# First stage of a pooling and state-space block: pooling size by size, a seven-place modulation ring, a first pass in thirds

**Profiler page.** The page is one execution under the profiler, slowest core; times in us unless marked ns, Lnnn a source line. Parts: engine busy times, 40 slices in busy tenths (PEclk is TensorE's granted clock), DMA queues, the critical chain, the costliest instruction groups (busy, mean ns, idle before and its releaser), DMA issues.

```text
span 843.7 us, 10019 instructions; the slowest of 8 cores (827.1 to 843.7 us)
## 1 busy us (share of the span) xinstructions
PE 642.8 (76%) x3752; PEld 432.7 (51%) x3752; DVE 489.7 (58%) x661; ACT 206.1 (24%) x405; POOL 363.2 (43%) x444
## 2 busy tenths in 40 slices
PE   2554487888989999997738169767875697989994
PEld 0010144555877788885415049634644594753441
DVE  6978596874514545443666597798389768000104
ACT  3560625352630110110001231102041322001011
POOL 1005674948685000003876199935787691000000
PEclk9985579999999999999859779797788677776998
DMA  8989888794248777749788877799788426744981
GB/s 221 324 214 280 271 266 258 254 263 159 74 100 244 199 217 221 218 120 167 211 241 244 236 182 196 169 216 235 182 183 218 160 66 201 280 137 113 335 293 50
DMA packets 85066, 173.37 MB, mean 205 GB/s; under 512 B 18549, under 2 KB 40309, under 8 KB 84121
## 3 DMA queue, kind: packets, MB, share of 16 engines
q1 hardware_dynamic: 53514, 139.49, 56.8%
q10 hardware_dynamic: 29952, 27.80, 13.8%
q0 software_dynamic: 1552, 5.44, 1.9%
HBM read 155.27 MB, written 13.24 MB: 200 GB/s over the span
## 4 chain that ended last, share of the span: by engine, by line
PE 53%; DMA 22%; DVE 8%; POOL 6%; SPq 4%; issue 4%; ACT 2%; ACTq 1%; DVEq 0%; POOLq 0%
PE ps L482 7%; PE ps L483 7%; PE ps L484 6%; PE ps L637 6%; DMA ada_buf<-in_ada_mod 4%; PE ps L586 4%; DMA w<-in_w_z 4%; DMA x_in<-in_xT 4%; PE ps L626 4%; PE ps L651 3%; DMA BT<-in_b_rows 3%; PE ps L598 3%; POOL hz L1472 3%; SPq L331 2%; PE ps L685 2%
## 5 line engine op out<-in xcount | busy, mean ns | idle before, releaser
L482 PE MATMUL ps<-h,w_hi 128*128 128x512 f32 (+1 forms) x384 | 143.8, 374 | 5.7 <-DVE w_lo L1146 5.5
L483 PE MATMUL ps<-h,w_hi 128*128 128x512 f32 (+1 forms) x384 | 139.6, 363 | 0.0
L484 PE MATMUL ps<-h,w_lo 128*128 128x512 f32 (+1 forms) x384 | 138.5, 361 | 0.0
L1548 POOL TENSOR_TENSOR TG<-BT,PT 128x512 f32<-128x512 f32 x32 | 43.8, 1368 | 200.1 <-DMA BT<-in_b_rows 197.0
L482 PEld LDWEIGHTS ps<-h,w_hi 128*128 128x128 f32 x384 | 74.0, 193 | 36.5 <-issue 21.4
L651 PE MATMUL ps<-X,E 128*128 128x160 f32 x256 | 49.2, 359 | 54.0 <-POOLq L1553 37.6
L586 PE MATMUL ps<-w,h_own 128*128 128x512 f32 x128 | 66.0, 662 | 27.6 <-DMA w<-in_w_z 27.6
L484 PEld LDWEIGHTS ps<-h,w_lo 128*128 128x128 f32 x384 | 74.0, 193 | 11.7
L483 PEld LDWEIGHTS ps<-h,w_hi 128*128 128x128 f32 x384 | 74.2, 193 | 10.5
L515 PE MATMUL ps<-ada_buf,cs 128*2 128x256 f32 x512 | 48.0, 475 | 40.7 <-DMA ada_buf<-in_ada_mod 34.9
L651 PEld LDWEIGHTS ps<-X,E 128*128 128x128 f32 x256 | 46.5, 236 | 60.9 <-issue 59.2
(11 more groups left out here) (246 smaller groups left out, 1236.6 us busy)
## 6 DMA issues: line engine op xcount, KB each, us to landing
ada_buf<-in_ada_mod SPq DMA_DIRECT2D x64, 512.0 KB, 6.9
gate_w<-in_ada_gate SPq DMA_DIRECT2D x32, 512.0 KB, 5.0
w<-in_w_z SPq DMA_DIRECT2D x32, 512.0 KB, 11.9
w<-in_out_w SPq DMA_DIRECT2D x32, 512.0 KB, 11.8
x_in<-in_xT SPq DMA_DIRECT2D x8, 1280.0 KB, 19.6
w<-in_w_pool SPq DMA_DIRECT2D x16, 512.0 KB, 10.5
w<-in_glu_w SPq DMA_DIRECT2D x16, 512.0 KB, 6.4
PT<-p_scr ACTq DMA_DIRECT2D x14, 512.0 KB
```

The costliest lines, as they stand in the source:

```text
L482: pe.matmul(dst, wh, ah, start=start, stop=False, skip_group_check=True)
L483: pe.matmul(dst, wh, al, start=False, stop=False, skip_group_check=True)
L484: return pe.matmul(dst, wl, ah, start=False, stop=stop, skip_group_check=True)
L1548: TT(t0, bt, pt[:, 0:1, :].broadcast_to([128, 2, GQ * 64]), ALU.mult)
```

**Timings so far.**

| what | us |
|---|---|
| median of 3 runs | 844.47 (843.46 to 850.47) |
| profiled execution, span of the slowest core | 843.7 |
| spans of the eight cores in it | 827.1 to 843.7 |
| TensorE busy | 642.8 (76%) |
| VectorE busy | 489.7 (58%) |
| GpSimd busy | 363.2 (43%) |
| ScalarE busy | 206.1 (24%) |
| data moved | 173.37 MB, mean 205 GB/s |

**Task.**

```python
shift, scale, gate = split(silu(c) @ ada_w + ada_b, 3)        # also for the context
h = rmsnorm(x, norm_g) * (1 + scale) + shift
proj = h @ in_w                                               # pool | ssm | z
# pooling mixer: 4 channel groups, centred box means of 2, 4, 8, 16 on the grid
pool_out = concat(((mean_w(u_g) - u_g) @ pool_w[g]) for w, g) * pool_scale
ssm_out  = glu(gelu(s5_forward(u_ssm) + s5_backward(u_ssm) + d * u_ssm))
x = x + gate * ((concat(pool_out, ssm_out) * silu(z)) @ out_w)
return rmsnorm(x, final_g)
```

**Change tried.**

- GpSimd pools the windows in the order 2, 4, 8, 16, each as soon as its vertical sums are there (`v_ready` counts windows), and VectorE's next vertical sum for a window waits only until GpSimd has read that pad (`pad_read`).
- `pdif` is cut into halves of two windows; four channel tiles (group 1) have a second home for them. The stores are issued by ScalarE behind its first h row of the group, no longer by GpSimd.
- The modulation ring has seven places for blocks 0 to 15, five for 16 to 47, four for 48 to 63; `ADA_AT` gives the place of each block.
- The first pass is laid one third of a row behind each block from 28 on (before: from 25 on, in three of four). 36 thirds, that is rows 0 to 11, then lie behind blocks, before it was rows 0 to 9.
- `spread_rms` comes behind block 4 (before 1), `turn_tables` behind block 6 (before 5); loads of the first pass's weights stand behind other blocks.

```diff
-        pdif = p1("pdif", [128, len(WINDOWS), 4, OWN])
+        pdif = [[p1(f"pdif0_{h}", [128, 2, 4, OWN]) for h in range(2)]]
...
+        ADA_ROWS = [KT - 4 + i for i in range(4)] + [8, 0, 1]
+        ada_buf = [nc.alloc_sbuf_tensor_at(f"ada_buf{i}", [128, 4, 256], f32, offset=hi_row(r)) for i, r in enumerate(ADA_ROWS)]
+        PD_AT = (0, 1, 0, 0)
+        pdif.append([in_row(9 + h)(f"pdif1_{h}", [128, 2, 4, OWN]) for h in range(2)])
-        STEP_N = 25
+        STEP_N = 28
+        for n in range(4 * KT):
+            room = range(7 if n < KT else 5 if n < 3 * KT else 4)
+            last = [max([m for m in range(n) if ADA_AT[m] == i], default=i - 8) for i in room]
+            i = min(room, key=lambda r: last[r])
+            ADA_AT.append(i)
+            ADA_TURN.append(ADA_AT.count(i))
+            ADA_HAD.append(last[i])
...
@@ SyncE
-            w1_at = {8: 0, 14: 1, 20: 2, 36: 3, 44: 4, 52: 5, 60: 6}
+            w1_at = {8: 0, 14: 1, 20: 2, 40: 3, 46: 4, 52: 5, 58: 6}
-                    if n >= 4:
-                        sp.wait_ge(sm("ada_used"), n - 3)
+                    if n == ADA_AT.index(4):
+                        sp.wait_ge(sm("lanes_laid"), 1)
+                    if n == ADA_AT.index(5):
+                        sp.wait_ge(sm("ss_done"), KT)
+                    if ADA_HAD[n] >= 0:
+                        sp.wait_ge(sm("ada_used"), ADA_HAD[n] + 1)
...
@@ TensorE
+            def first_pass(past):
+                if past == 0:
+                    pe.wait_ge(sm("rstd_evicted"), 1)
+                    pe.wait_ge(sm("pT_evicted"), 4)
+                if past >= 0:
+                    u_steps1(past // M1, past % M1)
                     if k == 0 and b > 0:
+                        first_pass(n - STEP_N)
                         pe.wait_ge(sm("mod_ready"), b)
-                    if n == 1:
+                    if n == 4:
                         spread_rms()
-                    if n == 5:
+                    if n == 6:
                         turn_tables()
-                    if past >= 0 and past % 4 < M1:
-                        u_steps1(past // 4, past % 4)
+                    if k > 0 or b == 0:
+                        first_pass(n - STEP_N)
...
@@ ScalarE, in the loop over the rows of h
+                    if k == 9:
+                        act.wait_ge(sm("pd_stored1"), 32)
...
+                    if k % 4 == 0:
+                        for h in range(2):
+                            act.dma_start(pd_scr[:, 2 * h:2 * h + 2, k:k + 4, :], pdif[PD_AT[b]][h][:, :, :, :]) \
+                                .then_inc(sm(f"pd_stored{PD_AT[b]}"), 16)
...
@@ VectorE, vertical(i) and the order of the calls
-                    dve.wait_ge(sm("pooled"), i)
+                def pad_free(j):
+                    if i > 0:
+                        dve.wait_ge(sm("pad_read"), len(WINDOWS) * (i - 1) + j + 1)
...
+                pad_free(0)
                 TT(summed(0, 1), own0, own1, ALU.add)
                 link(before(summed(0, 0), 1, own0))
+                dve.sem_inc(sm("v_ready"), 1)
...
             vertical(0)
             normalize(4, 8)
+            vertical(1)
             difference(0)
-            vertical(1)
...
@@ GpSimd
-            def store_differences(i):
-                gp.wait_ge(sm("dif_ready"), i + 1)
-                gp.dma_start(pd_scr[:, :, 4 * i:4 * i + 4, :], pdif[:, :, :, :]).then_inc(sm("pd_stored"), 16)
-
             for i in range(4):
-                gp.wait_ge(sm("v_ready"), i + 1)
-                if i > 0:
-                    gp.wait_ge(sm("pd_stored"), 16 * i)
-                for j, w in reversed(list(enumerate(WINDOWS))):
+                if i == 2:
+                    gp.wait_ge(sm("pd_stored0"), 32)
+                if i == 3:
+                    gp.wait_ge(sm("pd_stored0"), 32 * 2)
+                for j, w in enumerate(WINDOWS):
+                    gp.wait_ge(sm("v_ready"), len(WINDOWS) * i + j + 1)
...
+                        if d == 1:
+                            gp.sem_inc(sm("pad_read"), 1)
...
-                store_differences(i)
```

More of the change, by code:

```diff
@@ L124, in hybrid_block @@
         AS = [p1(f"AS{i}", [128, OC // 2 + 1, 2, SG]) for i in range(2)]
-        ada_buf = [nc.alloc_sbuf_tensor_at(f"ada_buf{i}", [128, 4, 256], f32, offset=hi_row(KT - 4 + i)) for i in range(4)]
+        ADA_ROWS = [KT - 4 + i for i in range(4)] + [8, 0, 1]
+        ada_buf = [nc.alloc_sbuf_tensor_at(f"ada_buf{i}", [128, 4, 256], f32, offset=hi_row(r)) for i, r in enumerate(ADA_ROWS)]
         rstd_bc = nc.alloc_sbuf_tensor_at("rstd_bc", [128, TOK], f32, offset=hi_row(11))
@@ L284, in hybrid_block, with pd_stored @@
         ADA = slice(0, 256)
+        ADA_AT, ADA_TURN, ADA_HAD = [], [], []
+        for n in range(4 * KT):
[5 more added lines that the diff above has]
+            ADA_HAD.append(last[i])
         U_DMAS = 16 * 2 * GQ
         Y_DMAS = 16 * L
+        def pd_stored(engine):
+            engine.wait_ge(sm("pd_stored0"), 32 * 3)
+            engine.wait_ge(sm("pd_stored1"), 32)
         def u_bank(m):
@@ L315, in _ @@
                     n = KT * b + k
-                    if n >= 4:
-                        sp.wait_ge(sm("ada_used"), n - 3)
-                    sp.dma_start(ada_buf[n % 4][:, :, :], a["ada_mod"][b, k]).then_inc(sm(f"ada_loaded{n % 4}"), 16)
+                    if n == ADA_AT.index(4):
[4 more added lines that the diff above has]
+                        sp.wait_ge(sm("ada_used"), ADA_HAD[n] + 1)
+                    sp.dma_start(ada_buf[ADA_AT[n]][:, :, :], a["ada_mod"][b, k]).then_inc(sm(f"ada_loaded{ADA_AT[n]}"), 16)
                     if n == 1:
@@ L349, in _ @@
                         if n == 0:
-                            sp.wait_ge(sm("pd_stored"), 16 * 4)
+                            pd_stored(sp)
                             sp.wait_ge(sm("u_stored1"), U_DMAS)
@@ L510, in _ @@
                     n = KT * b + k
-                    pe.wait_ge(sm(f"ada_loaded{n % 4}"), 16 * (n // 4 + 1))
                     if k == 0 and b > 0:
+                        first_pass(n - STEP_N)
                         pe.wait_ge(sm("mod_ready"), b)
+                    pe.wait_ge(sm(f"ada_loaded{ADA_AT[n]}"), 16 * ADA_TURN[n])
                     for q in range(4):
-                        mm = pe.matmul(ps[32 * q:32 * q + 2, 7, ADA], cs[:, k, :], ada_buf[n % 4][:, q, :],
+                        mm = pe.matmul(ps[32 * q:32 * q + 2, 7, ADA], cs[:, k, :], ada_buf[ADA_AT[n]][:, q, :],
                                        start=k == 0, stop=k == KT - 1)
                     mm.then_inc(sm("ada_used"), 1)
-                    if n == 1:
+                    if n == 4:
                         spread_rms()
-                    if n == 5:
+                    if n == 6:
                         turn_tables()
[L522 to L525, removed]
-                    if past >= 0 and past % 4 < M1:
-                        u_steps1(past // 4, past % 4)
+                    if k > 0 or b == 0:
+                        first_pass(n - STEP_N)
                 pe.wait_ge(sm("ada_row_ready"), 4 * (b + 1))
@@ L533, in _ @@
                 mm.then_inc(sm("mod_done"), 1)
-            for k in range((4 * KT - STEP_N + 3) // 4, KT):
-                for m in range(M1):
-                    u_steps1(k, m)
+            for past in range(4 * KT - STEP_N, M1 * KT):
+                first_pass(past)
             def gate_sum(c):
@@ L1152, in _ @@
             lanes()
+            dve.sem_inc(sm("lanes_laid"), 1)
             v, r, t = (nrm[n][:, :] for n in ("v", "r", "t"))
@@ L1167, in vertical @@
                 pad = pads
-                if i == 0:
-                    dve.wait_ge(sm("pads_zeroed"), 1)
-                else:
-                    dve.wait_ge(sm("pooled"), i)
+                def pad_free(j):
+                    if i == 0 and j == 0:
+                        dve.wait_ge(sm("pads_zeroed"), 1)
+                    if i > 0:
+                        dve.wait_ge(sm("pad_read"), len(WINDOWS) * (i - 1) + j + 1)
                 run = v_run[:, :, :]
@@ L1190, in vertical @@
                 own0, own1 = row(2 * NOTH), row(2 * NOTH + 1)
+                pad_free(0)
                 TT(summed(0, 1), own0, own1, ALU.add)
                 link(before(summed(0, 0), 1, own0))
+                dve.sem_inc(sm("v_ready"), 1)
                 link(before(run, 1, summed(0, 1)))
+                pad_free(1)
                 before(summed(1, 0), 2, run)
                 link(after(summed(1, 1), 0, run))
+                dve.sem_inc(sm("v_ready"), 1)
                 link(after(run, 0, summed(1, 0)))
@@ L1198, in vertical @@
                 link(after(run, 1, run))
+                pad_free(2)
                 before(summed(2, 0), 4, run)
                 link(after(summed(2, 1), 2, run))
+                dve.sem_inc(sm("v_ready"), 1)
                 link(after(run, 2, summed(2, 0)))
@@ L1205, in vertical @@
                     link(after(run, p, run))
```

(34 more changed lines are left out.)

**Forecast.** Transfers were taken to set the pace of the first 207 us; 6 to 8 us from the ring, 1 to 2 from earlier pooling and 1 to 2 behind the blocks summed to 8 to 12: 844.5 minus 10.5 is 834 us, range 824 to 845.

**Effect.** Change in run time: +1.0%.

| | before | after |
|---|---|---|
| median of 14 runs each, us | 845.20 | 854.43 |
| after over before | | 1.0101 (95% interval 1.0069 to 1.0132) |
| profiled span of the slowest core, us | 843.7 | 850.7 |
| start of the last block's last matmul, mean of the 8 cores, us | 202.8 | 210.7 |
| start of the last matmul of all passes of this projection, mean | 394.7 | 403.3 |

The kernel became 1.0% slower, where 834 us was forecast. The traces lose 7.9 us by the last block, 6.8 us by the last matmul of the first pass (241.8 against 235.0 us in the mean of the cores) and 8.6 us by the end of the projection, so most of the loss of 9.2 us is made in the changed stage. Medians here are over all runs, while ratios compare undisturbed runs alone, so the two need not agree exactly.

A forecast was written before the change was run, and what follows sets the result against it.

The forecast's parts named there:

- The deeper ring lifts the transfers, worth 6 to 8 us by block 48: First 118 us up to block 48: transfers rise from a mean 270 GB/s towards 287, gaining 5 to 7 per cent, 6 to 8 us.
- The 34.9 us that TensorE waited for blocks: First 207 us, while 64 modulation blocks stream: transfers set the pace, and TensorE waits 34.9 us for blocks, which end at 204.7 us.
- Pooling is only just on the path: GpSimd's pooling, freed of about 30 us, only just on the path: it sets when h of rows 4, 8 and 12 can be made.
- The last 16 blocks: End of the block stream, four places as before: a gain of perhaps 1 to 2 us from an earlier pooling.
- Two rows fewer behind the last block: Behind the blocks, two rows fewer are 8.7 us; rows 12 to 15 need the last modulation, so 1 to 2 us count.
- The way to the other side: Block stream: TensorE waits for h with blocks landed, stream ends 6 us later, about 851 us; slower by over 1%: 0.10.
- The stage behind passes it on: Stage behind the first pass, where TensorE is full: passes on the summed gain of 8 to 12 us.

**Why the prediction was wrong.**

The forecast was 834 us, 824 to 845, and faster; measured were 854.43 us, 1.0% slower (ratio 1.0101, interval 1.0069 to 1.0132).

**The main cause** is the first pass in thirds begun behind block 28. The first pass has 16 rows, one for each channel tile of h, of 24 matmuls each; a third of a row now stands behind every block from 28 on. Thus 36 thirds, rows 0 to 11, lie behind blocks, where before rows 0 to 9 did. Two rows of TensorE's work, 4.9 us each by the rows that follow the last block, moved ahead of the last block, and row 8 is asked for behind block 52 instead of 57, with 11 blocks still to come instead of 6. But h of row 8 comes only 3.7 us earlier, because VectorE and GpSimd make h four rows at a time, about 40 us apart (rows 0, 4 and 8 at 107.0, 147.5 and 187.1 us before). From h of row 8 to the last block TensorE needs 27 to 28 us for eleven blocks and eleven thirds, against 14 to 16 us for six blocks and five thirds in the kernel before and its near variants. The last block came at 210.7 instead of 202.8 us in the mean of the cores, although TensorE stood no longer ahead of it (44.2 against 46.6 us from the first block on): the two rows simply did not fit into its waits.

Behind the last block h of row 12 now hangs on the modulation which that block completes. Before, rows 10 and 11 filled this latency, now TensorE stood 7.3 us. What was saved behind the last block was mostly given back there, and what was added ahead of it remained. It is shown by both signs: the kernel before with thirds alone took 855.25 us (1.0115, interval 1.0025 to 1.0205), with row 8 awaited 8.0 us and row 12 7.6 us on the profiled core; the changed kernel with its thirds begun five blocks later gave 0.9966 (0.9921 to 1.0011).

Point by point:

- *The deeper ring lifts the transfers, worth 6 to 8 us by block 48.* This is the first step that failed, the largest term of the sum. With the deeper ring alone the kernel took 845.09 us (0.9980, interval 0.9938 to 1.0021), and the last block moved from 202.8 to 202.3 us. The blocks of group 0 ended 2.7 us earlier, then the next h, which came no earlier, took that up: TensorE stood 9.3 us for h of row 0, before 1.2 us. In the whole change block 48 began 5.6 us later than before (172.8 against 167.2 us). The deeper ring can only bring blocks, and TensorE's order also needs h. The 34.9 us that TensorE waited for blocks were read as the limit of the stage; with the ring alone 26.3 us of them remained and 10.9 us of waits for h came instead (profiled cores).
- *Pooling is only just on the path: it sets when h of rows 4, 8 and 12 can be made.* Right as a mechanism, and the step that should have decided the forecast: asking for rows 4 and 8 earlier cannot help when this chain sets them. I let it stand beside the sum and did not price it. For row 12 it held in the kernel before, where the fourth difference ended at 210.5 us and the last modulation at 207.2 us; in the changed kernel the difference ended at 206.0 us and the modulation, behind the late last block, at 215.1 us. The last 16 blocks, for which 1 to 2 us were counted from earlier pooling, took 37.9 us, before 35.6 us. The pooling by size was a gain in the traces: with ring and thirds both in place, the new pooling, stores and order brought the last block from 216.2 to 210.7 us; the ratios, 1.0143 and 1.0101, have intervals that overlap. Before, GpSimd idled 11.3, 9.4 and 9.5 us for its stores; of these 30 us, h of row 8 gained 3.7 us against the kernel before.
- *Two rows fewer behind the last block are 8.7 us, of which 1 to 2 us are had.* The mechanism was right: rows 12 to 15 need the last modulation, and rows 10 and 11 had hidden it. From the last block to the last matmul of the first pass it was 32.2 us before and 31.1 us after, so 1.1 us was had, as forecast; a row costs 4.9 us there and not 4.4. The other half of it was put at nothing, and this is the second step that failed: the two rows don't vanish, they are done ahead of the last block. There TensorE had 6.5 us of waits left behind row 4's first step and 0.5 us behind row 8's, in the mean of the cores of the kernel before, for 9.7 us of work, and the last block came 7.9 us later.
- *The way to the other side* was named: TensorE waits for h with landed blocks in hand, the stream ends 6 us later, 851 us. Its sign came true (last block 7.9 us later, 20.9 us of waits for h on the profiled core, 13.6 of them ahead of it), its account only in part: the waits for h replaced waits for blocks, and what made the stream longer was the work of the two rows. Its 851 us would have been 0.8% slower; slower by over 1% had a chance of 0.10. It was a side clause, though the profile had what was needed: the pooling starts of the second to fourth group at 110.7, 146.8 and 186.3 us say that h comes in steps of 36 to 40 us, while thirds ask for it every twelve blocks, and every sixteen before.
- *The stage behind passes it on* held roughly: 7.9 us at the last block, 6.8 us at the end of the first pass, 8.6 us at the end of the projection, 9.2 us in the medians. With the thirds alone on the kernel before it was less exact, 13.1 us at the last block and 9.2 us at the end of the projection; why the later passes took 3 us back there is open.

Two other theories that the trace suggests were tried and fell. The second vertical sums ahead of the first difference hold the first difference back by 12.8 us in the mean of the cores; with the order put back the changed kernel still took 853.60 us (1.0105), and with the same swap in the kernel before it took 847.63 us (1.0020, interval 0.9985 to 1.0055). And part of VectorE's sums take twice as long beside GpSimd; with each pooling held back until all its vertical sums were there they ran at full speed, but pooling started later and the ratio was 1.0167 (1.0056 to 1.0278).

What stays open: the changed kernel with its first pass as before (from block 25 on, three of four) has the earliest last block (199.5 us) and a profiled execution of 836.05 us, but its six runs (median 849.26 us) gave no ratio. Whether ring and pooling together make a kernel measurably faster than before is therefore not shown. The changed kernel with the first pass as before and also the first difference put back ahead was not tried.

**What to carry to other kernels.**

When steps of one stream are laid behind another stream's blocks, write down for each group of steps when its input can exist and how many blocks are still to come at that point; the stream cannot end before that time plus the time of those blocks with their steps, however deep its ring. Work laid ahead of the stream's end is free only as far as the engine has waits left there to hold it. Leave as filler behind the last block the work that doesn't depend on it: work moved ahead of it saves little where the next group has to wait for that block's result anyhow. A wait for transfers in an engine's list is not proof that the transfers are the limit; ask what the engine would wait for next if they were there.

**What the runs showed of the hardware.**

VectorE and GpSimd slow each other when both work on on-chip tiles. The vertical sums (128 x 256, two tile inputs) that add to the running sum take a mean 485 ns in the kernel before, where GpSimd stands still beside them. In the changed kernel, where GpSimd pools beside some of them, one group of 16 takes a mean 983 ns and the other 623 ns; single ones took 2.33 and 2.57 us beside GpSimd instructions of about 2.4 us. GpSimd is slowed too: its sum of 128 x 536 took 1.08 us with VectorE idle and 2.21 us beside VectorE, both in the kernel before. ScalarE's h instructions took 1.71 to 1.77 us for two in both kernels. The Trainium skill, "SBUF — State Buffer", section "Who interferes with whom", states that a VectorE instruction with two SBUF inputs contends with a GpSimd instruction that reads SBUF. The Trainium skill, "SBUF — State Buffer", section "Summary: rules for kernel authors", states that the second one to issue is blocked until the first finishes. These traces agree: a sum of 0.48 us took up to 2.57 us, about the length of the GpSimd instruction beside it. What I had not expected is that this overlap still paid: without it h of row 8 came 4.5 us later.

TensorE's granted clock fell where it waited: in the stretch from 100 to 120 us of the changed kernel, with 8.5 us busy of 20, it was 0.55, so mostly at the lower level of 1.2 GHz, and in the next, with 20.0 us busy, 1.00, that is 2.4 GHz. The first matmul behind each wait for h took 0.77 to 0.80 us, the same instruction 0.50 us at full clock, so a wait costs somewhat more than its length: row 12, behind its wait of 7.3 us, took 6.9 us to row 13's first step, in the kernel before 4.9 us.
